# A two-layer hybrid decoder: ten dense SwiGLU groups computed in 64-row halves of the TensorE array

**Profiler page.** The page is one execution under the profiler, slowest core; times in us unless marked ns, Lnnn a source line. Parts: engine busy times, 40 slices in busy tenths (PEclk is TensorE's granted clock), DMA queues, the critical chain, the costliest instruction groups (busy, mean ns, idle before and its releaser), DMA issues.

```text
span 1339.4 us, 16909 instructions
## 1 busy us (share of the span) xinstructions
PE 1330.6 (99%) x6957; PEld 1109.6 (83%) x6958; DVE 1126.6 (84%) x818; ACT 933.0 (70%) x787; POOL 130.5 (10%) x143
## 2 busy tenths in 40 slices
PE   9999999999999999999999999999999999999998
PEld 8879888898788888888888888888888888888886
DVE  6867666677678999998998889889888988988997
ACT  6675444465777777777777777777777777777774
POOL 3410000021047500000000000000000000000010
PEclk9999999999999999999999999999999999999999
DMA  9845555646369999999999999999999999999994
GB/s 308 254 160 190 189 190 190 189 154 197 130 214 370 393 390 388 394 358 375 398 382 365 390 393 376 376 387 382 366 394 394 369 374 390 390 366 369 395 395 182
DMA packets 199155, 430.79 MB, mean 322 GB/s; under 512 B 9768, under 2 KB 42816, under 8 KB 199072
## 3 DMA queue, kind: packets, MB, share of 16 engines
q1 hardware_dynamic: 193952, 415.40, 85.7%
q0 software_dynamic: 4576, 13.50, 2.7%
q10 hardware_dynamic: 544, 0.75, 0.2%
HBM read 417.56 MB, written 7.36 MB: 317 GB/s over the span
## 4 chain that ended last, share of the span: by engine, by line
PE 96%; DMA 1%; POOL 1%; DVE 1%; SPq 0%; ACT 0%; issue 0%; DVEq 0%; POOLq 0%
PE ps L1479 92%; PE ps L1772 2%; DMA raw<-in_w_in 1%; POOL work_b L560 1%; PE ps L1743 0%; PE ps L1505 0%; PE ps L1641 0%; DMA work_b<-in_conv_w 0%; DMA hT_both<-hpad 0%; SPq L455 0%; DVE w_low L1035 0%; DVE xr L1339 0%; ACT w_high L726 0%; PE ps L1607 0%; POOL tmp L600 0%
## 5 line engine op out<-in xcount | busy, mean ns | idle before, releaser
L1035 DVE TENSOR_TENSOR w_low<-raw,w_high 128x2048 fp32r<-128x2048 f32 x387 | 892.2, 2306 | 132.9 <-ACT w_high L726 132.5
L726 ACT ACTIVATE w_high<-raw 128x2048 fp32r<-128x2048 f32 x389 | 745.3, 1917 | 267.8 <-PE ps L1479 267.3
L1479 PE MATMUL ps<-w_high,hT_both 128*128 128x512 f32 (+1 forms) x1920 | 599.3, 389 | 0.3 <-DVE w_low L1035 0.3
L1479 PEld LDWEIGHTS ps<-w_high,hT_both 128*128 128x128 f32 x1920 | 358.8, 188 | 71.9 <-DVE w_low L1035 0.8
L1479 PE MATMUL ps<-w_low,hT_both 128*128 128x512 f32 (+1 forms) x960 | 370.7, 386 | 0.0
L1479 PE MATMUL ps<-w_high,act_both 128*128 128x512 f32 x1072 | 342.4, 391 | 0.0
L1479 PEld LDWEIGHTS ps<-w_high,act_both 128*128 128x128 f32 x1072 | 201.4, 188 | 41.5 <-issue 0.3
L1479 PEld LDWEIGHTS ps<-w_low,hT_both 128*128 128x128 f32 x960 | 180.7, 188 | 34.8
L1479 PE MATMUL ps<-w_low,act_both 128*128 128x512 f32 x536 | 208.9, 390 | 0.0
L1479 PE MATMUL ps<-hT_both,w_high 128*128 128x256 f32 (+1 forms) x640 | 140.1, 339 | 0.0
L1479 PEld LDWEIGHTS ps<-hT_both,w_high 128*128 128x128 f32 x640 | 108.9, 190 | 11.0 <-DVE hT_both L1048 0.2
(11 more groups left out here) (276 smaller groups left out, 708.0 us busy)
## 6 DMA issues: line engine op xcount, KB each, us to landing
raw<-in_moe_w_gate SPq DMA_DIRECT2D x112, 1024.0 KB, 7.9
raw<-in_moe_w_up SPq DMA_DIRECT2D x112, 1024.0 KB, 7.7
raw<-in_moe_w_down SPq DMA_DIRECT2D x112, 1024.0 KB, 7.6
raw<-in_w_in SPq DMA_DIRECT2D x13, 1024.0 KB, 5.6
raw<-in_dense_w_gate SPq DMA_DIRECT2D x11, 1024.0 KB, 5.5
raw<-in_dense_w_up SPq DMA_DIRECT2D x11, 1024.0 KB, 5.3
raw<-in_dense_w_down SPq DMA_DIRECT2D x11, 1024.0 KB, 5.0
raw<-in_w_out SPq DMA_DIRECT2D x8, 1024.0 KB, 6.8
```

Source lines behind the costliest of these rows:

```text
L726: act.activation(w_part[0][:, s % PART_RING, :], raw[:, s % RAW_RING, :], ACT.Copy).then_inc(w_high_done, 1)
L1035: dve.tensor_tensor(w_part[1][:, q, :], raw[:, r, :], w_part[0][:, q, :], ALU.subtract).then_inc(w_low_done, 1)
L1479: return pe.matmul(out_, lhsT, rhs, start=start, stop=stop, skip_group_check=True)
```

**Starting point.**

| what | value |
|---|---|
| median of three runs | 1340.79 us (1340.49 to 1340.97) |
| span of the profiled execution | 1339.4 us |
| busy TensorE matmul / weight load | 1330.6 us (99%) / 1109.6 us (83%) |
| busy VectorE / ScalarE | 1126.6 us (84%) / 933.0 us (70%) |
| TensorE in the chain that ended last | 96% |
| granted TensorE clock, mean | 1.000 |

**Computes.**

```python
# x (1, 256, 1024) float32; two layers
for layer in range(2):
    h = rms_norm(x, attn_norm_g[layer])
    proj = h @ w_in[layer]                       # q | k | v | conv value | conv gate
    x = x + concat([attention(proj), conv(proj)]) @ w_out[layer]
    h = rms_norm(x, ffn_norm_g[layer])
    if layer == 0:                               # dense, width 2816
        x = x + (silu(h @ w_gate) * (h @ w_up)) @ w_down
    else:                                        # top-2 of 8 experts, width 3584
        x = x + moe_swiglu(h, w_router, moe_w_gate, moe_w_up, moe_w_down)
```

**Modification.** In the ten loop steps each 128-row product becomes two products of 64 rows. One takes partitions 0 to 63 and one partitions 64 to 127, they stand next to each other in the program and write different banks. A second phase repeats this with the two banks exchanged, so that each bank gets both halves of the sum. Between the phases a semaphore keeps the two halves off one bank. Gate and up are taken as gate phase one, up phase one, gate phase two, up phase two; down goes over both token blocks in phase one and again in phase two. Each pair moves as many columns as the one matmul did; TensorE gets twice as many matmuls and weight loads in these groups. `w_used` of the gate slot is counted at the end of gate phase two.

```diff
@@ -226,6 +226,7 @@
         gate_scaled = sem("gate_scaled")
         dense_scaled = sem("dense_scaled")
         gate_taken = sem("gate_taken")
+        rows_swapped = sem("rows_swapped")
         up_taken = sem("up_taken")
         ident_ready = sem("ident_ready")
         gain_spread = sem("gain_spread")
@@ -1691,19 +1692,45 @@
                 pe.wait_ge(cat_low_done, 4 * l + 4)
                 project(3)
 
+            def row_tiles(first, w, wcols, tokens, out, start, stop):
+
+                for (o, h) in ((0, 0), (1, 1)) if first else ((0, 1), (1, 0)):
+                    rows = slice(h * HD, (h + 1) * HD)
+                    last = mm(out[o], w[rows, :][:, wcols[o]], tokens[rows], start and first, stop and not first)
+                return last
+
             def dense_gate_up(s, n):
 
-                for m in range(2):
-                    w = slot(s + m, 8)
-                    if n:
-                        pe.wait_ge((gate_taken, up_taken)[m], n)
-                    for f in range(2):
-                        cols = slice(f * P, (f + 1) * P)
+                for first in (True, False):
+                    for m in range(2):
+                        w = slot(s + m, 8)
+                        if first and n:
+                            pe.wait_ge((gate_taken, up_taken)[m], n)
+                        if not first:
+                            pe.wait_ge(rows_swapped, 4 * n + m + 1)
+                        cols = [slice(f * P, (f + 1) * P) for f in range(2)]
                         for k in range(KC):
-                            mm(ps[:, 2 * m + f, :], w[0][:, k, cols], hT_pair[:, k, :, :], k == 0)
+                            row_tiles(first, w[0][:, k, :], cols, hT_pair[:, k, :, :], [ps[:, 2 * m + f, :] for f in range(2)], k == 0, False)
                         for k in range(KC):
-                            last = mm(ps[:, 2 * m + f, 0:S], w[1][:, k, cols], hT[0][:, k, :], False, k == KC - 1)
-                    last.then_inc(w_used, 1)
+                            last = row_tiles(first, w[1][:, k, :], cols, hT[0][:, k, :], [ps[:, 2 * m + f, 0:S] for f in range(2)], False, k == KC - 1)
+                        last.then_inc(rows_swapped if first else w_used, 1)
+
+            def dense_down_tiles(s, u, n):
+
+                w = slot(s, 2)
+                a = [t[:, u, :].rearrange("p (f t) -> p f t", f=2) for t in act_part]
+                for first in (True, False):
+                    for t in range(NB):
+                        if not first:
+                            pe.wait_ge(rows_swapped, 4 * n + 3 + t)
+                        for f in range(2):
+                            for ap, wp in TERMS:
+                                for (hf, h) in ((0, 0), (1, 1)) if first else ((0, 1), (1, 0)):
+                                    rows = slice(h * HD, (h + 1) * HD)
+                                    last = mm(ps[:, 4 + 2 * t + hf, :], a[ap][rows, f, t * P:(t + 1) * P], w[wp][rows, f, hf * 512:(hf + 1) * 512], False)
+                        if first:
+                            last.then_inc(rows_swapped, 1)
+                last.then_inc(w_used, 1)
 
             def dense_down(s, u, start, stop):
                 w = slot(s, 2)
@@ -1879,7 +1906,7 @@
                     pe.wait_ge(rstd_copied, 2)
                     for bank in range(4, 8):
                         mm(ps[:, bank, 0:P], zero_r[:, :], zero_r[:, :], True)
-                dense_down(b + 4 + 3 * f, f % 2, False, False)
+                dense_down_tiles(b + 4 + 3 * f, f % 2, f)
             pe.wait_ge(act_low_done, DG)
             dense_down(S_FRONT[1] - 1, 0, False, True)
             front(1)
```

**Estimate beforehand.** The prediction took TensorE alone to bound the dense groups. Per step, -0.67 us for long pairs and +0.38 us for short ones gave -0.29 us, over ten steps -2.9 us: 1338.0 us, range 1329 to 1350.

**Outcome.** The edit hardly moved the run time (+0.33%).

The changed kernel takes 1344.92 us (1344.26 to 1345.84), the kernel before 1340.66 us in the same comparison: a ratio of 1.0033, 95% interval 1.0021 to 1.0044. The change makes the kernel slower by 4.3 us.

The account below looks back on a forecast made before the run.

Parts of the forecast that it names:

- only TensorE's stream counts: Dense groups: TensorE alone bounds them, 181 us on matmuls without a break, so the change counts only by altering its stream.
- the later release of the gate slot: Dense gate and up: the gate slot is released later, which should stay hidden because the other engines have slack.
- The sum of the pairs: Ten dense steps: per step long pairs give -0.67 us, short ones +0.38 us, -0.29 us in all; ten steps -2.9 us.
- The halves do run side by side: Read from the scores: a pair costs about one full matmul; without overlap the ten steps would double, to about 1507 us.
- The route to slower that it named: Dense steps: long pairs keep 230 and 227.5 ns, short ones pay 131 ns or slightly more; adds about 5 us, 1346 us.

**Why the prediction was wrong.**

The prediction forecast 1338.0 us, 2.8 us less than before; the changed kernel took 1344.9 us, 4.3 us more.

**The step that failed: that only TensorE's stream counts.** The prediction took this from the chain, which stayed on TensorE's matmuls for 181 us. Of what the new order does to the other engines it named one thing, the later release of the gate slot, which should stay hidden behind their slack. That release did stay hidden. Two other effects of the same order stood at nothing in its sum, and they are the main cause. The first step needs its up slot 2.8 us earlier, where the kernel before had a margin of 1.8 us: TensorE waits until the slot's low part is ready at 115.15 us. And gate is complete after three quarters of gate and up instead of half, so that VectorE's work for both comes in one stretch of 9.2 us: the last activations, which had 0.3 us in hand, are 1.2 us late. A chain on TensorE alone doesn't show such margins; what lies off it can take longer only as far as they go. In the steps between, the margin is wide: in the last but one the activations were ready 10 us before their use.

In the changed kernel's trace these two ends cost 1.50 and 1.38 us, and the median span (first to last recorded instruction) grew by 2.7 us. With the same order in full rows, without a half-row product in the dense stage, the kernel took 1344.0 us against 1340.63 us, showed both waits, and lost 1.17 and 1.33 us at the two places. With the change kept in the eight inner steps alone it took 1341.39 us and showed neither wait. Of VectorE's 9.2 us 4.4 went to two weight slots; whether the wait at the end would go with these moved was not tried.

**The sum of the pairs, mis-sized.** The prediction priced a pair of half-row matmuls that moves 512 columns (long) at 217 ns instead of 227.5 to 230 ns and one that moves 256 (short) at 131 instead of 119 ns, taken from the attention scores, and added ten steps up to -2.9 us. Measured, a long pair takes 230 ns in gate and up, a short one 119 ns, and a step's down 5.47 us instead of 5.46 us: the term is zero. The estimate took busy times rounded to a tenth of a microsecond, less one modelled length, over seven steps; a rounding of 0.05 us is 7 ns a pair, near the gain that it was to find. It was also carried from a float32 stream, where an instruction shows as two records, to fp32r.

**What was right.** The halves do run side by side, as the prediction read from the scores; without that ten steps of 16.6 us would have doubled. The page "TensorEngine Tiling (Array Packing)" of the Trainium skill says under "Key Properties" that different tiles can execute weight loads and matmuls in parallel. The trace agrees, with 16 half-row matmuls in the 1.84 us that eight full ones took. The products here contract over full 128-row chunks, and here two halves saved nothing.

**The route to slower that it named** was another one: long pairs as before and short ones at 131 ns, ending at 1346 us. The time came near that for a different reason; short pairs kept their 119 ns. That it lies within the stated range of 1329 to 1350 us is luck.

**A part that nothing in the trace announced.** In a second comparison the change took 4.2 us more, of which about 1.3 us lie outside the span. Time less span is 1.57 us in the kernel before and 2.83 us in the changed one on the same chip. With as many instructions added to the kernel before, as small matmuls, it was 1.56 us; with the change in eight or nine of the ten steps 1.59 and 1.68 us; and with 128 waits that do nothing put into the changed kernel 1.63 us. So neither the count of instructions nor the work of the halves sets it by itself. In the last of these the time didn't fall: the span grew by 5.15 us, of which the waits explain about 4.0; the rest is about the 1.2 us that time less span had lost. What the 1.3 us are stays open.

**Changes between full and half rows.** With the change in the inner steps only, the dense stage ended 0.49 us later than before, a quarter of a microsecond at each of the two places. The full change pays 0.3 us of this kind in its first step, around four full-row matmuls on zeros; the prediction had no term for it. The page "TensorEngine Tiling (Array Packing)" of the Trainium skill says under "Key Properties" that changing the tiling mode drains TensorE. The trace agrees in that the first start after such a change comes 0.32 us after the one before it instead of 0.22 us; the drain itself it doesn't show.

**What to carry to other kernels.**

Where a product already fills 128 rows, price two 64-row halves side by side as one full matmul; splitting it gained nothing here. What halves are worth for products of 64 rows no run here compares. When an order changes what is needed first and what is complete last, check the first and the last pass of the loop by themselves, with the margins in the timeline: ten steps here had the same order, and only the outer two paid for it. And compare time with span before a loss of a microsecond is sought in the trace.

**What the runs showed of the hardware that was not expected.**

- Time less span moved between 1.6 and 3.0 us with the program: for the change medians of 3.02 and 2.83 us in two sets of runs (2.51 to 3.16 us in thirteen runs), for the same change with 128 idle waits ahead 1.63 us (1.56 to 1.72 us in four).
- The 128 satisfied waits kept TensorE from its next matmul for 3.96 us, by division about 31 ns each.
- The 880 matmuls of 16 columns took (1525.55 - 1339.05) / 880 = 0.21 us each by the median spans. In the profiled execution the granted clock was 0.50, the lower level of 1.2 GHz, between 50 and 150 us, while TensorE did only these. Two of its four runs had a mean clock of 0.999 and above and took 1528.8 us, no less than the others (1525.1 and 1525.5 us), so the clock doesn't account for it; the reason stays open.
